# A two-layer streaming encoder on eight cores: three feed-forward slices per token tile at the start, with the first norm spread between them

**Profile.** The page is one execution under the profiler, slowest core; times in us unless marked ns, Lnnn a source line. Parts: engine busy times, 40 slices in busy tenths (PEclk is TensorE's granted clock), DMA queues, the critical chain, the costliest instruction groups (busy, mean ns, idle before and its releaser), DMA issues.

```text
span 2910.6 us, 46123 instructions; the slowest of 8 cores (2900.1 to 2910.6 us)
## 1 busy us (share of the span) xinstructions
PE 2741.4 (94%) x15728; PEld 1486.7 (51%) x15728; DVE 1332.6 (46%) x2420; ACT 836.8 (29%) x1638; POOL 171.3 (6%) x271
## 2 busy tenths in 40 slices
PE   5999999878888987999999999999989998999998
PEld 2555555434454442555555555555545554555554
DVE  3233244566675766243243542432666354424336
ACT  4110102331656665101102301011444553010113
POOL 0000000014001000000000000001000000000000
PEclk9999999989999997999999999999999999999999
DMA  6321321162222030312222213123212002131213
GB/s 154 55 41 26 48 44 23 9 65 53 36 46 37 20 41 1 55 31 42 41 36 38 41 23 56 24 42 55 50 33 32 1 1 34 29 51 21 49 30 117
DMA packets 73692, 118.64 MB, mean 41 GB/s; under 512 B 27232, under 2 KB 45312, under 8 KB 73456
## 3 DMA queue, kind: packets, MB, share of 16 engines
q0 software_dynamic: 48976, 88.11, 19.9%
q1 hardware_dynamic: 24496, 27.58, 3.1%
HBM read 186.39 MB, written 17.34 MB: 70 GB/s over the span
## 4 chain that ended last, share of the span: by engine, by line
PE 86%; DVE 6%; issue 4%; ACT 2%; DMA 1%; SPq 1%; DVEq 0%; ACTq 0%
PE ps L466 86%; DVE arena L1355 2%; SPq L1691 1%; DVE arena L1165 1%; DVE xT L1215 1%; DMA cpc<-arena 0%; DVE arena L1265 0%; DMA xT<-xT_in 0%; DVE arena L1321 0%; ACT arena L994 0%; DMA yT<-arena 0%; DVE arena L1421 0%; DVE xT L1532 0%; DVE arena L1360 0%; DVE arena L1348 0%
## 5 line engine op out<-in xcount | busy, mean ns | idle before, releaser
L466 PE MATMUL ps<-arena,poolA 128*128 128x416 bf16 (+1 forms) x8320 | 1481.3, 340 | 27.1 <-DVE arena L1274 16.6
L466 PEld LDWEIGHTS ps<-arena,poolA 128*128 128x128 bf16 x8320 | 814.2, 98 | 675.9 <-issue 49.4
L466 PE MATMUL ps<-arena,poolB 128*128 128x416 bf16 (+3 forms) x4456 | 776.8, 331 | 38.9 <-DVE xT L1215 16.3
L1200 DVE TENSOR_TENSOR arena<-ps,arena 128x416 bf16<-128x416 f32 (+1 forms) x440 | 258.6, 588 | 952.3 <-PE ps L466 952.3
L887 ACT ACTIVATE arena<-ps 128x416 bf16<-128x416 f32 (+1 forms) x440 | 226.4, 515 | 1434.7 <-PE ps L466 1431.9
L466 PEld LDWEIGHTS ps<-arena,poolB 128*128 128x128 bf16 (+1 forms) x4456 | 413.3, 98 | 388.1 <-issue 86.0
L1189 DVE SCALAR_TENSOR_TENSOR xT<-ps,xT 128x416 f32<-128x416 f32 (+1 forms) x640 | 375.6, 587 | 206.6 <-PE ps L466 206.5
L466 PE MATMUL ps<-arena 128*128 128x512 bf16 (+9 forms) x1932 | 371.3, 318 | 36.4 <-DVE arena L1321 13.8
L466 PEld LDWEIGHTS ps<-arena 128*128 128x128 bf16 (+4 forms) x1932 | 169.9, 98 | 196.0 <-issue 114.1
L1165 DVE SCALAR_TENSOR_TENSOR arena<-xT,pv_sb,arena 128x416 bf16<-128x416 f32 (+3 forms) x280 | 169.1, 641 | 54.3 <-ACT arena L871 29.0
L1355 DVE TENSOR_REDUCE arena<-ps 128x1 f32<-128x512 f32 (+2 forms) x320 | 174.8, 599 | 22.9 <-PE ps L466 21.7
(11 more groups left out here) (116 smaller groups left out, 791.8 us busy)
## 6 DMA issues: line engine op xcount, KB each, us to landing
poolA<-wgu POOLq DMA_DIRECT2D x88, 512.0 KB, 5.2
poolB<-wd POOLq DMA_DIRECT2D x88, 256.0 KB, 8.9
xT<-xT_in SPq DMA_DIRECT2D x32, 208.0 KB, 11.2
yT<-arena SPq DMA_DIRECT2D x32, 208.0 KB, 2.2
poolA<-ewa POOLq DMA_DIRECT2D x10, 512.0 KB, 9.5
vv<-arena SPq DMA_DIRECT2D x32, 128.0 KB, 1.7
kT<-arena SPq DMA_DIRECT2D x16, 208.0 KB, 1.9
poolA<-owa POOLq DMA_DIRECT2D x6, 512.0 KB, 5.3
```

Of the source, the lines that this page charges most:

```text
L466: return pe.matmul(out, lhsT=lhsT, rhs=rhs, start=start, stop=stop, skip_group_check=True)
L1200: dve.tensor_tensor(out=hT[gi % 2][:, fl, t0:t0 + m], in0=PS[2 + b][:, :m], in1=sg[b][:, :m], op=ALU.mult).then_inc(*sig("h", "h", i, f, t))
```

**Timings so far.**

| what | value |
|---|---|
| time, median of 3 | 2912.13 us (2909.34 to 3372.29) |
| the profiled execution's own time | 2912.17 us |
| its span, slowest core (all cores) | 2910.6 us (2900.1 to 2910.6) |
| granted TensorE clock, all cores | 0.982 to 0.986 |
| TensorE matmul busy | 2741.4 us (94%) |
| VectorE, ScalarE, GpSimd busy | 1332.6, 836.8, 171.3 us |
| chain that ended last | TensorE 86%, VectorE 6%, issue 4% |

**Reference program.**

```python
D_MODEL, D_FF, SEQ, DEC_SEQ, DEPTH = 1024, 2816, 2048, 16, 2

def rmsnorm(x, g):
    xf = x.astype(jnp.float32)
    y = xf * lax.rsqrt(jnp.mean(xf * xf, axis=-1, keepdims=True) + EPS)
    return y.astype(x.dtype) * g

def swiglu(h, wg, wu, wd):
    return (jax.nn.silu(h @ wg) * (h @ wu)) @ wd

def run_trunk(x, prm, sconv_ctx, cconv_ctx, past):
    for l in range(DEPTH):
        i = l // 2
        x = x + 0.5 * swiglu(rmsnorm(x, prm['ffn1_g'][l]), prm['ffn1_wg'][l], prm['ffn1_wu'][l], prm['ffn1_wd'][l])
        h = rmsnorm(x, prm['mix_g'][l])
        if l % 2 == 0:
            y, k, v, lf, sc = even_mixer(h, ...)   # short conv and forgetting attention
        else:
            y, gv, cc = odd_mixer(h, ...)          # spatial gating and a conv of width 31
        x = x + y
        x = x + 0.5 * swiglu(rmsnorm(x, prm['ffn2_g'][l]), prm['ffn2_wg'][l], prm['ffn2_wu'][l], prm['ffn2_wd'][l])
    return (rmsnorm(x, prm['final_g']), ...)
```

**Patch.** For the first feed-forward alone, slices 0 to 2 are run tile by tile (tile 0: slices 0, 1, 2; tile 1: slices 0, 1, 2; ...) and slice 3 onwards as before. Ahead of that only tile 0 is normed. The norm of tile t+1 is put into tile t: its eight sum matmuls between the gate and the up matmuls of slice 0, its Ln and Exp after the Silu of slice 0, its eight normed chunks after the products of slices 0 and 1, four each. The gate matmuls of slice 0 now wait for one normed chunk at a time. Of the eight squares ScalarE makes six and GpSimd two; ScalarE's for tile t+2 come after the last Silu of tile t. The buffer of the squares is the one of the other feed-forward norms. GpSimd starts the loads of gate/up slices 0 and 1 ahead of its constants, slice 2 after its squares of tile 0 and slice 3 after those of tile 1. The norm gains (pv) are loaded in the middle of tile 0's chunks.

```diff
--- before.py
+++ after.py
@@ -177,6 +177,20 @@
     return jobs
 
 
+FIRST = 3
+
+
+def ffn_steps(i):
+
+    steps = [("gu", 0, fl, t) for t in range(5) for fl in range(FIRST)] if i == 0 else []
+    for kind, gi, fl in ffn_jobs():
+        if kind == "down":
+            steps.append((kind, gi, None, None))
+        elif i > 0 or gi > 0 or fl >= FIRST:
+            steps += [(kind, gi, fl, t) for t in range(5)]
+    return steps
+
+
 def weight_items():
 
     items = []
@@ -313,7 +327,6 @@
         hT = [cv.bf16(5 * NT).rearrange("p (c n) -> p c n", c=5), cv.bf16(6 * NT).rearrange("p (c n) -> p c n", c=6)]
         sg = [cv.bf16(512) for _ in range(2)]
         sq_ffn = cv.bf16(DC * 512).rearrange("p (c n) -> p c n", c=DC)
-        sq_start = arena[:, BASE + 10320 + 512:BASE + 10320 + 512 + DC * 256].bitcast(BF16).rearrange("p (c n) -> p c n", c=DC)
 
 
         cv = Carver(BASE)
@@ -403,7 +416,7 @@
             c0 = TT[cc + 1][0] + 128 * (j % 3)
             return xn[:, j // 3, c0:c0 + 128]
 
-        SQ8 = [sq_start, sq_ffn, sq_even, sq_ffn, sq_ffn, sq_odd, sq_ffn]
+        SQ8 = [sq_ffn, sq_ffn, sq_even, sq_ffn, sq_ffn, sq_odd, sq_ffn]
 
 
         items = weight_items()
@@ -465,10 +478,12 @@
             def mm(out, lhsT, rhs, start, stop):
                 return pe.matmul(out, lhsT=lhsT, rhs=rhs, start=start, stop=stop, skip_group_check=True)
 
-            def proj(b, w, t, src):
+            def proj(b, w, t, src, normed=None):
 
                 t0, n = TT[t]
                 for c in range(DC):
+                    if normed is not None:
+                        pe.wait_ge(*of("xn", normed, t, c))
                     ins = mm(PS[b][:, :n], w[:, c, :], src[:, c, t0:t0 + n], c == 0, c == DC - 1)
                 return ins
 
@@ -490,19 +505,21 @@
             def ffn(i):
                 k = [0, 2, 3, 5][i]
 
-                def gu(gi, fl):
+                def gu(gi, fl, t):
                     f = GROUPS[gi][0] + fl
                     w = wA(("wgu", i, f))
-                    pe.wait_ge(*of("load", "wgu", i, f))
-                    for t in range(5):
-                        b = count["gu"] % 2
-                        count["gu"] += 1
-                        if f == 0:
-                            pe.wait_ge(*of("xn", k, t, DC - 1))
-                        take(b, ("sg", i, f, t))
-                        proj(b, w[:, 0], t, xn).then_inc(*sig(f"ps{b}", "gate", i, f, t))
-                        take(2 + b, ("h", i, f, t))
-                        proj(2 + b, w[:, 1], t, xn).then_inc(*sig(f"ps{2 + b}", "up", i, f, t))
+                    if t == 0:
+                        pe.wait_ge(*of("load", "wgu", i, f))
+                    b = count["gu"] % 2
+                    count["gu"] += 1
+                    if f == 0 and i > 0:
+                        pe.wait_ge(*of("xn", k, t, DC - 1))
+                    take(b, ("sg", i, f, t))
+                    proj(b, w[:, 0], t, xn, 0 if f == i == 0 else None).then_inc(*sig(f"ps{b}", "gate", i, f, t))
+                    if f == i == 0 and t < 4:
+                        norm_tile(0, t + 1)
+                    take(2 + b, ("h", i, f, t))
+                    proj(2 + b, w[:, 1], t, xn).then_inc(*sig(f"ps{2 + b}", "up", i, f, t))
 
                 def down(gi, c, t):
                     f0, G = GROUPS[gi]
@@ -515,9 +532,9 @@
                                  hT[gi % 2][:, fl, t0:t0 + n], fl == 0, fl == G - 1)
                     ins.then_inc(*sig(f"ps{b}", "y", i, gi, c, t))
 
-                for kind, gi, fl in ffn_jobs():
+                for kind, gi, fl, t in ffn_steps(i):
                     if kind == "gu":
-                        gu(gi, fl)
+                        gu(gi, fl, t)
                         continue
                     f0, G = GROUPS[gi]
                     for f in range(f0, f0 + G):
@@ -833,8 +850,7 @@
                 norm_tile(5, 4)
 
             pe.wait_ge(*of("const", 7))
-            for t in range(5):
-                norm_tile(0, t)
+            norm_tile(0, 0)
             ffn(0)
             even_conv()
             even_attn()
@@ -844,6 +860,10 @@
             odd_gates()
             odd_conv()
             ffn(3)
+
+
+        def x_loaded(c, t):
+            return "load x", t, c
 
 
         def prog_act(act):
@@ -873,18 +893,22 @@
             def ffn(i):
                 n = 0
                 hist = []
-                for kind, gi, fl in ffn_jobs():
+                for kind, gi, fl, t in ffn_steps(i):
                     if kind != "gu":
                         continue
                     f = GROUPS[gi][0] + fl
-                    for t, (t0, m) in enumerate(TT):
-                        b = n % 2
-                        n += 1
-                        hist.append((i, f, t))
-                        act.wait_ge(*of("gate", i, f, t))
-                        if n > 2:
-                            act.wait_ge(*of("h", *hist[n - 3]))
-                        act.activation(out=sg[b][:, :m], in_=PS[b][:, :m], func=AF.Silu).then_inc(*sig("sg", "sg", i, f, t))
+                    m = TT[t][1]
+                    b = n % 2
+                    n += 1
+                    hist.append((i, f, t))
+                    act.wait_ge(*of("gate", i, f, t))
+                    if n > 2:
+                        act.wait_ge(*of("h", *hist[n - 3]))
+                    act.activation(out=sg[b][:, :m], in_=PS[b][:, :m], func=AF.Silu).then_inc(*sig("sg", "sg", i, f, t))
+                    if i == f == 0 and t < 4:
+                        norm_rstd(0, t + 1)
+                    if i == 0 and f == FIRST - 1 and t < 3:
+                        norm_squares(0, t + 2, x_loaded, range(6))
                 for t in range(5):
                     norm_tile([1, 3, 4, 6][i], t, lambda c, t: ("res", i, LG, c, t))
 
@@ -1133,8 +1157,9 @@
                 silu(4)
                 norm_tile(5, 4, x_ready)
 
-            for t in range(5):
-                norm_tile(0, t, lambda c, t: ("load x", t, c))
+            norm_squares(0, 0, x_loaded, range(6))
+            norm_rstd(0, 0)
+            norm_squares(0, 1, x_loaded, range(6))
             ffn(0)
             even_conv()
             even_attn()
@@ -1189,16 +1214,19 @@
                     dve.scalar_tensor_tensor(out=xT[:, c, t0:t0 + m], in0=PS[b][:, :m], scalar=0.5, in1=xT[:, c, t0:t0 + m],
                                              op0=ALU.mult, op1=ALU.add).then_inc(*sig("res", "res", i, gi, c, t))
 
-                for kind, gi, fl in ffn_jobs():
+                for kind, gi, fl, t in ffn_steps(i):
                     if kind == "gu":
                         f = GROUPS[gi][0] + fl
-                        for t, (t0, m) in enumerate(TT):
-                            b = n % 2
-                            n += 1
-                            dve.wait_ge(*of("up", i, f, t))
-                            dve.wait_ge(*of("sg", i, f, t))
-                            dve.tensor_tensor(out=hT[gi % 2][:, fl, t0:t0 + m], in0=PS[2 + b][:, :m], in1=sg[b][:, :m],
-                                              op=ALU.mult).then_inc(*sig("h", "h", i, f, t))
+                        t0, m = TT[t]
+                        b = n % 2
+                        n += 1
+                        dve.wait_ge(*of("up", i, f, t))
+                        dve.wait_ge(*of("sg", i, f, t))
+                        dve.tensor_tensor(out=hT[gi % 2][:, fl, t0:t0 + m], in0=PS[2 + b][:, :m], in1=sg[b][:, :m],
+                                          op=ALU.mult).then_inc(*sig("h", "h", i, f, t))
+                        if i == 0 and f < 2 and t < 4:
+                            for c in range(4 * f, 4 * f + 4):
+                                norm_part(0, t + 1, c)
                     elif gi < len(GROUPS) - 1:
                         for c in range(DC):
                             for t in range(5):
@@ -1565,9 +1593,8 @@
 
             dve.wait_ge(*of("const", 5))
             dve.wait_ge(*of("load pv"))
-            for t in range(5):
-                for c in range(DC):
-                    norm_part(0, t, c)
+            for c in range(DC):
+                norm_part(0, 0, c)
             ffn(0)
             even_conv()
             even_attn()
@@ -1580,6 +1607,29 @@
 
 
         def prog_pool(pool):
+            def load(lo, hi):
+                for ring, name in items[lo:hi]:
+                    slot, before = place[name][1:]
+                    if ring == "B" and 3 <= slot <= 6 and before == ("ewo", slot - 3) or ring == "B" and before == ("wd", 0, 21):
+                        pool.wait_ge(*of("o", 7, 4))
+                    elif before in (("ewl",), ("ewv", 0)):
+                        pool.wait_ge(*of("o", 7, 4))
+                    elif before is not None:
+                        pool.wait_ge(*of(*used_last(before)))
+                    src, n = w_source(name)
+                    dst = (ringA if ring == "A" else ringB)[:, slot, 0:n]
```

(37 more changed lines are left out.)

**Predicted.** Bound first by the input's arrival and norms, then by TensorE. Moving 240 matmuls under the arrival ends slice 2 at 71 us instead of 92; 21 us less 2 gives a gain of 19: 2893 us, range 2883 to 2905.

**Outcome.** Run time went down by 0.66%.

The changed kernel takes 2894.16 us (median of 10 runs), the kernel before 2914.23 us in the runs beside it. The ratio is 0.9934, with a 95% interval of 0.9923 to 0.9946: 19 us less (16 to 22). The time is inside the predicted range and 1 us above the predicted value.

What follows compares the result with a forecast made beforehand.

Steps and rivals of the forecast that it cites:

- What bounds the start before: Start before the change: input's arrival and norms, then TensorE without stop from 50.87 us, 0.171 us a matmul; slice 3 near 92.
- Tile 0's start: Tile 0's normed chunks: expected near 18 to 20 us instead of 23, with two weight loads instead of four competing.
- Tile 1 as the next stop: TensorE at tile 1's sums: waits for tile 1's last chunk, estimated at 24 to 27 us, and goes on near 26.
- The landing itself: Input of tile 1: its last chunk was estimated to arrive at 24 to 27 us.
- The pace behind it: TensorE from tile 1's sums on: 48 matmuls and 8 sums in 9.6 us a tile, read from 0.171 us a matmul.
- The tile's length: Each interleaved tile: 48 matmuls and 8 sums, 9.6 us, with possible TensorE stalls of 0 to 1.5 us a tile.
- the side on which the prediction saw the danger: Slower case: ScalarE, GpSimd's squares and late weights stretch each tile to about 15 us, ending at 101 us, 2921 us total.
- The sum: End of slice 2: 26 + 8.2 + 28.8 + 8.2 = 71 us against 92, gain 21, less 2, so 19 us.
- Those 2: Deduction of 2 us from the 21 us gain, for ScalarE's chain stalling TensorE and slice-2 weights landing late.

**Why the prediction was right, and where it was off.**

**The main cause.** The kernel is 19 us faster (ratio 0.9934, 0.9923 to 0.9946) because three feed-forward slices' matmuls now run while the input still lands and is normed. The start of the first down matmul (the mark, mean over the eight cores) moved from 135.3 to 119.0 us, 16.3 us, and the mean span by 16.9. With only the order of the slices put back, all else of the change kept, the mark went back to 134.5 us and the time to 2912.1 us (ratio 0.9989, 0.9966 to 1.0013). The load order, the early gains and GpSimd's squares give 0.8 us alone. But the load order counts beside the new slice order: with all four weight loads issued at 1.55 us, ahead of GpSimd's constants, the mark is 124.5 us, 5.5 us later. That is not the worth of the new load order against the old one, which issued the four at 3.75 us; tile 0's last chunks landed at 25.0 us in that version, at 19.9 in the kernel before and at about 18.6 in the changed one. How much of the 16.3 us would be left with the old load order was not measured.

**What bounds the start before: right.** The prediction had TensorE stand until 50.87 us and then never stop. Its pace was read as 0.171 us a matmul, from 117 in 20 us. Over a longer stretch, 575 in 100 us, it is 0.174, since in 20 us the matmuls cut by the window's ends count for more. The first seven gate matmuls also ran at half that pace, which costs another 1.2 us. So the end of slice 2 was near 93.5 us (mark 135.3 less 240 matmuls, 41.8 us), not 92.

**Tile 0's start: too early by about 3 us.** The prediction put its normed chunks at 18 to 20 us; they came at 22.31, only 0.7 us ahead of before. Two things were missed. First, the last chunks of tile 0 landed little sooner, at about 18.6 us against 19.9. Second, the squares on GpSimd add to the chain: two of them take 1.72 us in a row, from 18.58 us on. With all squares on ScalarE the chunks came at 20.93. What the landing won was so mostly spent again, and the scale of tile 0 was ready hardly sooner than before; its Exp, before and after:

```profile
21.77 0.55 ACT L871 ACTIVATE arena<-arena 128x416 f32<-128x416 f32 x1
```

```profile
21.66 0.55 ACT L891 ACTIVATE arena<-arena 128x416 f32<-128x416 f32 x1
```

Before, VectorE then waited for the norm gains until 22.99 us; now it starts 0.1 us after the Exp. So 0.6 of the 0.7 us come from loading the gains early.

**Tile 1 as the next stop: wrong step.** The prediction let TensorE wait at tile 1's sums and go on at 26 us. Tile 1's last squares were ready at 27.1 us, but TensorE was then still in slice 0's first gate, whose eight matmuls follow VectorE's chunks one by one; it began the sums at 28.59 and the up matmuls at 31.36. VectorE's eight chunks took 5.84 us there instead of 4.59, while GpSimd squared tile 1's chunks (24.95 to 27.13 us). The landing itself was right: it was put at 24 to 27 us, and the last two squares waited for it until 24.95 (32.16 us before the change).

**The pace behind it: the missing term is the clock.** The eight sums from 28.59 us on and the first six up matmuls ran at 0.346 us, twice the later 0.174: 416 columns in 0.346 us is 1.2 GHz, in 0.174 us it is 2.4. The column of the granted clock shows 1.00 there, but the trace has no clock record before 33 us on this core. With TensorE's waits in tile 0 filled by small matmuls the same sums took 1.40 us instead of 2.77 on the slowest core; on another core of that version, where the granted clock was 0.50 from 26 to 32 us, they took 2.78. The Trainium skill, "TensorE: Matmul & The Clock Gate", section "What's actually happening", says that the default state is throttled and that activity releases it, at 1.2 and 2.4 GHz. By that rule a TensorE that mostly waited before 23 us starts slow; the trace agrees, with 0.346 and 0.174 us.

**The tile's length: right.** Predicted were 9.6 us for 48 matmuls and 8 sums plus 0 to 1.5 us of stalls; measured were 9.84 and 9.85 from 41.33 us on. (The stretch ahead of them, 28.59 to 41.33, has as many matmuls and took 12.74 us, for the half clock and some 0.6 us of waits for chunks.) ScalarE's table loads are there, two of 1.28 us a tile, and cost TensorE nothing in these two tiles: the norm's chain ends while slices 1 and 2 run. This cover is the part that the prediction did not name. With one slice tile by tile, a tile took 10.5 us for 24 matmuls, at a granted clock of 0.84, and the kernel took 2921.6 us, ratio 1.0040 (1.0018 to 1.0061). With two slices the mark was 132.5 us and the time 2909.0 us (ratio 0.9989, 0.9978 to 0.9999); on a core that kept its full clock a tile then took 9.7 us, of which TensorE was busy for 8.03. So the side on which the prediction saw the danger, tiles stretched by the norm's chain, was real; with three slices, whose matmuls take 9.75 us a tile, it stays just hidden.

**The sum: the direction and the size of the gain right, its terms less so.** The prediction had slice 2 end at 71 us; the mark less 41.8 us gives 77. That is 6 us later: on the slowest core TensorE went on at 28.59 us instead of 26 (2.6 us, the late and slow chunks of tile 0), ran at half clock until about 33 us (14 matmuls in 4.7 us, some 2.3 us lost), waited 0.6 us for chunks near 41 us, and its 56 matmuls a tile take 9.75 us, not 9.6 (0.8 us over the rest). Against 93.5 us before it is 16.3 us, where the prediction wrote 21 and then took off 2 for ScalarE and late weights. Those 2 did not appear in the form it gave; the weights of slice 2 never stopped TensorE. That the forecast of 2893 us lies 1 us from the measured 2894.16 is in part luck: at the mark it was 2.7 us too good, and the timed gain came out 3 us larger than the mark's.

**What stays open.** The times don't resolve the 2.3 us that the mark gains without GpSimd's squares. How much the load order adds beside the new slice order was measured only against the version with all four loads first. Of the 3 us between the mark and the timed runs, some 2 are the choice of execution: the mean span over the cores is 2887.7 us in the profiled one and 2885.9 on average over the nine comparable ones, of which the profiled one is the longest. The marks of the others are not on record, so where in the kernel those 2 us lie stays open.

**What to carry to other kernels.**

Where the input's arrival and a norm stand ahead of dense matmuls, run several weight slices per tile: enough that their matmuls are longer than the norm's whole ring (sums, scale, normed chunks, gate, product), which was here about 10 us. Fewer can lose, since each pause costs its own length and can bring half clock on top: one slice was slower than none (ratio 1.0040), two about broke even (0.9989), three gained (0.9934). Don't issue weight loads ahead of the first input tile that are not needed yet; the same order was worth 5.5 us less with all four issued first. And price a new engine's help by the chain it enters, not by the load it takes off: the two squares on GpSimd lengthened the one tile in which nothing could hide them.

**What the runs showed of the hardware beyond what was expected.**

- TensorE's pace after idling: 0.346 us for 416 columns where the busy engine takes 0.174. In the version with one slice, with waits of 2 us in every tile, the granted clock was 0.84 in such a tile (46.19 to 56.73 us) and 0.91 over the first 100 us.
- GpSimd's squares and VectorE's chunks slow each other. Eight chunks took 4.59 us without GpSimd's squares beside them and 5.84 with them. In the version with two slices one chunk, with a square beside it (from its timeline, slowest core), took 1.26 us instead of the usual 0.57, and that square 1.22 instead of 0.86:

```profile
26.07 1.22 POOL L1629 TENSOR_TENSOR arena<-xT 128x416 bf16<-128x416 f32 x1
26.47 1.26 DVE L1190 SCALAR_TENSOR_TENSOR arena<-xT,pv_sb,arena 128x416 bf16<-128x416 f32 x1
```

The Trainium skill, "GPSIMD Engine Reference", section "1. Specifications", names contention on the SBUF interfaces with VectorE instructions that have two SBUF inputs. The chunk operation reads xT and the scale, both in SBUF, and the trace agrees, with 5.84 against 4.59 us.
